# Expert gate and up weights loaded as eight neighbouring rows to a partition

**Profile.** The page is one execution under the profiler, slowest core; times in us unless marked ns, Lnnn a source line. Parts: engine busy times, 40 slices in busy tenths (PEclk is TensorE's granted clock), DMA queues, the critical chain, the costliest instruction groups (busy, mean ns, idle before and its releaser), DMA issues.

```text
span 2433.5 us, 31574 instructions
## 1 busy us (share of the span) xinstructions
PE 2171.8 (89%) x10294; PEld 1269.3 (52%) x10295; DVE 899.2 (37%) x1744; ACT 697.3 (29%) x1189; POOL 232.0 (10%) x227
## 2 busy tenths in 40 slices
PE   5989999999799898989479899899997998989893
PEld 4767667788533333333156676677885333333331
DVE  4775464435411111111248654744454111111112
ACT  4336543232211111111134365432322111111110
POOL 2050031000000000000101400410000000000001
PEclk9989999999899999999779899999998999999997
DMA  9522011135399999999811221121353999999995
GB/s 292 219 70 70 35 70 70 70 112 178 137 381 391 390 390 393 390 390 393 289 44 70 70 70 38 67 72 67 139 180 130 390 391 393 390 392 392 390 391 196
DMA packets 264013, 547.66 MB, mean 225 GB/s; under 512 B 43936, under 2 KB 46176, under 8 KB 263760
## 3 DMA queue, kind: packets, MB, share of 16 engines
q1 hardware_dynamic: 221856, 497.06, 55.0%
q0 software_dynamic: 41824, 49.32, 6.4%
q10 hardware_dynamic: 240, 0.09, 0.0%
HBM read 511.87 MB, written 36.44 MB: 225 GB/s over the span
## 4 chain that ended last, share of the span: by engine, by line
PE 78%; DVE 10%; issue 6%; ACT 4%; DMA 2%; POOL 0%; DVEq 0%; ACTq 0%; POOLq 0%
PE bank L800 31%; PE bank L873 19%; PE bank L843 10%; PE bank L890 9%; PE bank L852 2%; ACT hT L1077 2%; PE bank L701 2%; DVE ring_r L1152 2%; DVE S L1246 2%; PE bank L712 1%; DVE rr L1142 1%; PE bank L668 1%; PE bank L682 1%; DVE rr L1273 1%; DVE small L1242 1%
## 5 line engine op out<-in xcount | busy, mean ns | idle before, releaser
L800 PE MATMUL bank<-hT_r,ring_r 128*128 128x512 f32 x1632 | 549.7, 411 | 13.8 <-DVE ring_r L1152 7.7
L800 PEld LDWEIGHTS bank<-hT_r,ring_r 128*128 128x128 f32 x1632 | 320.4, 196 | 100.8 <-DVE ring_r L1152 20.3
L800 PE MATMUL bank<-X_r,ring_r 128*128 128x512 f32 x816 | 328.9, 403 | 0.0
L873 PE MATMUL bank<-ring,hT 128*64 128x512 f32 x1024 | 236.7, 616 | 37.1 <-issue 35.2
L1375 DVE TENSOR_TENSOR hT<-hT,bank 128x256 f32<-128x256 f32 x64 | 26.9, 421 | 644.6 <-ACT hT L1086 644.6
L1152 DVE TENSOR_TENSOR ring_r<-ring,ring_r 128x1024 fp32r<-128x1024 f32 x166 | 204.2, 1236 | 144.7 <-ACT ring_r L948 137.7
L843 PE MATMUL bank<-hn,PT 128*64 128x512 f32 x1056 | 242.9, 600 | 7.9 <-DVE PT L1350 7.9
L873 PE MATMUL bank<-mix,hT 128*64 128x512 f32 x1024 | 226.2, 594 | 20.6 <-issue 20.6
L948 ACT ACTIVATE ring_r<-ring 128x1024 fp32r<-128x1024 f32 x166 | 173.0, 1052 | 58.3 <-PE bank L800 35.1
L873 PEld LDWEIGHTS bank<-ring,hT 128*64 128x64 f32 x1024 | 84.0, 142 | 187.2 <-issue 187.2
L800 PEld LDWEIGHTS bank<-X_r,ring_r 128*128 128x128 f32 x816 | 160.4, 197 | 35.5 <-issue 3.6
(11 more groups left out here) (195 smaller groups left out, 2506.2 us busy)
## 6 DMA issues: line engine op xcount, KB each, us to landing
mix<-in_w_up SPq DMA_DIRECT2D x32, 2048.0 KB, 22.8
mix<-in_w_gate SPq DMA_DIRECT2D x32, 2048.0 KB, 18.8
ring<-in_w_up SPq DMA_DIRECT2D x32, 2048.0 KB, 22.5
ring<-in_w_gate SPq DMA_DIRECT2D x32, 2048.0 KB, 18.6
ring<-in_w_down SPq DMA_DIRECT2D x32, 2048.0 KB, 19.9
mix<-in_w_down SPq DMA_DIRECT2D x32, 2048.0 KB, 20.2
ring<-in_w_in SPq DMA_DIRECT2D x28, 2048.0 KB, 8.3
results_by_slot<-hT POOLq DMA_DIRECT2D x64, 256.0 KB, 12.3
```

The costliest lines, as they stand in the source:

```text
L800: ins = pe.matmul(ps[:, :], stationary, moving, start=first and j == 0, stop=last and j == 2)
L873: ins = pe.matmul(bank[2][BLK * h:BLK * (h + 1), :], xTe[:, k % 4, k // 4, :], gate_up[p][:, :, o:o + F // 2], start=(k == 0), stop=(k == ...
```

**Starting point.**

| | before |
|---|---|
| median of three runs | 2434.32 us (2429.94 to 2438.51) |
| span of the profiled execution | 2433.5 us |
| TensorE busy | 2171.8 us (89%) |
| VectorE, ScalarE, GpSimd busy | 899.2, 697.3, 232.0 us |
| DMA | 264013 packets, 547.66 MB |
| of these queue 1 (SyncE) | 221856 packets, 497.06 MB, 55.0% of 16 engines' span |

**Task.**

```python
def hier_moe(x, norm_g, w_rg, w_re, w_gate, w_up, w_down):
    h = rms_norm(x, norm_g).reshape(t, d)
    g_prob = jax.nn.softmax((h @ w_rg).astype(jnp.float32), axis=-1)
    e_logits = (h @ w_re).astype(jnp.float32).reshape(t, N_GROUPS, EXPERTS_PER_GROUP)
    # top group, top two experts in it, their weights; tokens sorted into blocks by expert
    ...
    def expert_block(args):
        xblk, e = args
        return (jax.nn.silu(xblk @ w_gate[e]) * (xblk @ w_up[e])) @ w_down[e]
    yb = lax.map(expert_block, (xb, block_e)).reshape(buf, d)
    y = jax.ops.segment_sum(yb.astype(jnp.float32) * buf_w[:, None], buf_tok, num_segments=t)
    return x + y.reshape(bsz, s, d).astype(x.dtype)
```

**Modification.** The loads of gate and up put rows 8q to 8q + 7 of the matrix on partition q, where rows q, 128 + q, 256 + q and so on lay. The router weights are loaded in the same order. The second normalisation reads X and the gain with a step of 8 and writes hn with its features in that order, so that a chunk of 128 columns of hn holds the features 8q + k. The down weights are loaded as before.

```diff
             def expert_weights(l, e, p, which):
 
                 s = 3 * p + which
-                src = (w_gate, w_up, w_down)[which]
-                dst = (slot8, slot8, slot4)[which][s]
-                src = src[bass.ds(l, 1), bass.ds(e, 1)].rearrange("a b (k q) n -> q (a b k) n", q=P)
+                src = (w_gate, w_up, w_down)[which][bass.ds(l, 1), bass.ds(e, 1)]
+                if which == 2:
+                    dst, src = slot4[s], src.rearrange("a b (k q) n -> q (a b k) n", q=P)
+                else:
+                    dst, src = slots[s], src.rearrange("a b (q k) n -> q (a b k n)", q=P)
                 sp.dma_start(dst, src).then_inc(w_arr[s], 16)
...
                 pl.dma_start(wr[:, :, 0:NG], w_router_group[bass.ds(l, 1)].rearrange(
-                    "a (k q) n -> q (a k) n", q=P)).then_inc(gain2_in, 16)
+                    "a (q k) n -> q (a k) n", q=P)).then_inc(gain2_in, 16)
                 pl.dma_start(wr[:, :, NG:NG + NE], w_router_expert[bass.ds(l, 1)].rearrange(
-                    "a (k q) n -> q (a k) n", q=P)).then_inc(gain2_in, 16)
+                    "a (q k) n -> q (a k) n", q=P)).then_inc(gain2_in, 16)
...
-                    dv.scalar_tensor_tensor(out=hn[:, t, :], in0=X[:, t, :], scalar=rstd[:, t:t + 1],
-                                            in1=gains[:, which, :], op0=ALU.mult, op1=ALU.mult)\
+                    rows, x_in_t, gain = hn[:, t, :], X[:, t, :], gains[:, which, :]
+                    if which == 1:
+                        rows = rows.rearrange("p (k q) -> p k q", q=P)
+                        x_in_t, gain = (v.rearrange("p (q k) -> p k q", q=P) for v in (x_in_t, gain))
+                    dv.scalar_tensor_tensor(out=rows, in0=x_in_t, scalar=rstd[:, t:t + 1],
+                                            in1=gain, op0=ALU.mult, op1=ALU.mult)\
                         .then_inc(hn_done, 1)
```

**Outcome.** Change in run time: +3.8%.

The changed kernel takes 2525.78 us in the median against 2434.49 us before, a ratio of 1.0381 (95% interval 1.036 to 1.0403): 91 us slower. The profiled execution spans 2527.3 us.

The account below looks back on a forecast made before the run. The prediction took the DMA engines, full at 390 GB/s, to bound the expert stage, with TensorE close behind. From 2434 us it took 36 for fewer packets and added 2 for normalisation and router loads: 2400 us, range 2378 to 2540.

Parts of the forecast that it names:

- DMA sets the pace of the expert stage, at 390 GB/s: Expert stage: DMA engines are full at 390 GB/s; 6.55 MB an expert takes 16.8 us, 64 times, 1075 us.
- Fewer packets are worth 29 to 50 us, 0.45 to 0.8 us a block: Gate and up loads: 1792 packets fewer an expert, at 4 to 7 ns each over 16 engines, save 29 to 50 us.
- TensorE starts to bind at about 41 us of gain: Expert stage: TensorE has 3.8 us of room in 100, 41 us in 1075, and starts to bind there.
- Strided normalisation and router loads cost 1 to 3 us: Second normalisation and router loads: run twice a layer or less and cost 1 to 3 us.
- The sum: Whole kernel: 2434 - 36 + 2 = 2400 us, with no term for the result store; faster given 0.5.
- The rival: Result store: small packets alternate with 16 KB ones, ScalarE waits every block, 1.5 to 2 us each, near 2545 us; slower 0.4.
- the slower case: Result store: landing grows from 12.5 us beyond an expert's 16.8 us, kernel ends near 2545 us; chance 0.4.

**Why the prediction was wrong.**

The forecast was 2400 us, with a range of 2378 to 2540; the kernel took 2525.78 us. The main cause of the loss is the wait for the result store. Each block's result leaves by one DMA of GpSimd, from one buffer, and ScalarE may not write the next result until it has landed. With 16 KB weight packets beside it the landing went from 12.3 to 17.2 us in the median. The copy into the buffer and the next issue take 1.3 to 1.5 us more, so the way round is longer than the 16.8 us in which a block's weights came. ScalarE's wait went from 82.6 us in 13 times to 752.3 us in 61. Two buffers in turn, nothing else changed, brought the 16 KB kernel to 2387.95 us; going back to 2 KB packets alone, in the new feature order, brought it to 2441.6 us.

- *DMA sets the pace of the expert stage, at 390 GB/s.* Right for the kernel before. After the change it was wrong: 367 GB/s with the engines at 0.90 to 0.95, since weights were issued late. From 700 to 1150 us the loads waited 386 us for TensorE to free a slot, where they had waited 29 us.
- *Fewer packets are worth 29 to 50 us, 0.45 to 0.8 us a block.* Right in kind where the store is out of the way, but too small: 41.7 us with two result buffers in both kernels (2429.68 to 2387.95 us), 48.9 us with a short store in both (2411.01 to 2362.1 us), each after the cost of the feature order. Between the first and the last store of the two layers, which leaves that cost out, it was 52.8 us (1018.9 to 966.1) and 59.9 us (1004.5 to 944.6) in 62 steps from store to store, 0.85 and 0.97 us a block. The rate went from 391 to 414 and from 396 to 423 GB/s. This gain exists in the changed kernel and can't be had there.
- *TensorE starts to bind at about 41 us of gain.* This took the 3.8 us of idle time of one stretch, 700 to 800 us. In the three that follow TensorE was busy 90.4 to 91.3 of 100 us, so the mean of the four leaves 7.8 us in 100, some 84 us in 1075. It had that room: with the short store and 16 KB packets it was busy 98.02 of 100 us at full clock, and the kernel was at 2362.1 us, 72 us under the one before.
- *Strided normalisation and router loads cost 1 to 3 us.* Undersized. The kernel with the new order and 2 KB packets was 7 us slower than the one before. Its first store went out 249.6 us after the first merge instruction of VectorE (683.2 less 433.6), and 243.7 us (678.1 less 434.4) before: that is 5.9 us more, and 5.9 us again in the second layer (249.5 for 243.6), 12 us in all, the upper end of the interval of the 7 us. Eight of the 16 normalisations of VectorE now read with a step of 8; the mean of the 16 rose from 1284 to 1725 ns, and each of the eight took about 2170 ns, 3.5 us more for the four of a layer. Part of this is hidden: 1.7 us had been lost when the fourth ended. The other 4.2 us were lost at TensorE. Its granted clock fell to 0.5, the lower of its levels (1.2 and 2.4 GHz), at 635.9 us, soon after the router's first matmul (635.0 us), where in the kernel before it fell at 640.2 us, behind the last one. Those 32 matmuls took 6.5 us for 3.9, the transposes between them and the first gather of rows 0.8 us more each. In the 16 us up to 632 us TensorE had been busy 15.3 us, for 16.0 before.
- *The sum leaves the store out, as the lesser chance.* This is the step that failed: the sum put the longer landing of the store at nothing. The rival had it, with its mechanism and with 2545 us, and was given 0.4 against 0.5. Its mechanism was right, turn by turn, and its count of 32 packets on every engine fits the records; it had 1.5 to 2 us a block, where the stores showed 1.3 us (82 us in 62 steps from store to store). What it did not see is that only two engines carry the data, 32 packets of 4 KB each, and that the other 448 packets of a store are 8 bytes long: that tells the remedy. With the store cut so that 16 engines share it, the landing fell to 6.3 us and the kernel to 2362.1 us.
- *What the profile had held already.* A store took 12.3 us to land, and ScalarE waited for it 13 times; with copy and issue it had a margin of some 3 us under a block. 8 us of the landing were 32 turns behind packets of 0.09 us. With packets of 0.65 us, 16 of them an expert on each engine, and the 4 KB packets of down for the other 16, I estimate 17 to 18 us for those turns, and that does not fit into the margin. Worked out in this way, the slower case was the likelier one.

The weight packets of 4 KB bear the same rule out from between: the landing 14.4 us, shorter than a block, and the kernel at 2416.92 us, faster than before. The difference of the two profiled executions splits so: 82 us lie between the first and the last stores of the two layers, where the wait is; 12 us are the feature order's, 5.9 us in each layer. Against the 16 KB kernel with two result buffers the wait cost 138 us, since it took back what the packets had given as well. What stays open is a shift of 6 us ahead of the experts that comes and goes: the first merge started at 440.6 us for 434.4 in the changed kernel and at 439.2 us in one run with the old order, and the kernel before lost as much ahead of its second merge, so that it cancels in this pair.

**What to carry to other kernels.**

Before making the packets of a saturating DMA stream larger, look for a small DMA that runs beside it and whose landing is waited for: it gets one turn for each large packet, so its time is its packets per engine times the time of the large packet. Spread such a DMA over all engines (here 64 as the slowest dimension on both sides, in place of 2 on one), or give it a second buffer; both made the larger packets a gain here. And read the margin of each landing against the period of the loop, not the wait that it causes today.

**What the hardware showed that I had not expected.**

- A turn of an engine is a whole packet, whatever its size: on an engine that carried a store, its 4 KB packets started every 0.24 us beside 2 KB packets, every 0.31 us beside 4 KB packets and every 0.76 us beside 16 KB packets.
- A DMA of 256 KB whose destination has a dimension of 2 outermost took 12.3 us to land beside 2 KB packets, with its data on two engines and 448 packets of 8 bytes beside them; two DMAs of half the size, with 64 outermost, had none of these, took 5.2 us each, and the weights' rate rose by 5 GB/s.
- Fixed cost of a packet: the weights came at 391, 403 and 414 GB/s with gate and up in packets of 2, 4 and 16 KB, the last with two result buffers. A 2 KB packet took 87 ns in the median and a 16 KB packet 611 ns: eight small ones take 85 ns more, 12 ns for each of the seven packets saved.
- VectorE took 1284 ns for 1024 float32 elements in order, and about 2170 ns where two operands were read with a step of 32 bytes. The Trainium skill (SBUF — State Buffer, Door 1: The DMA port swizzle) says that a step of up to 4 float32 is free, and that each access that crosses to a new 16-byte line costs; a step of 8 at 1.7 times the time agrees.
